# Softmax numerators written to SBUF, looser waits on the scores, and five convolution taps and a gate projection put later

**Profile.** One profiled execution on the slowest core, in us unless ns is written; L12 is line 12 of the kernel. 1 busy time (PEld: TensorE's weight loads), 2 busy tenths in 40 slices (PEclk: granted clock), 3 DMA queues, 4 the chain that ended last, 5 costly groups with the idle time before them and its releaser, 6 DMA issues.

```text
span 913.0 us, 18225 instructions
## 1 busy us (share of the span) xinstructions
PE 876.7 (96%) x7019; PEld 844.9 (93%) x7019; DVE 546.9 (60%) x1553; ACT 481.3 (53%) x921; POOL 620.9 (68%) x274
## 2 busy tenths in 40 slices
PE   7999899998998899999999999999999999999995
PEld 7999899988997789999999998888999999999995
DVE  5987647772244734445337998766556666641165
ACT  6755455553444446555564566655564444544451
POOL 3899645555885635554877799444577888888980
PEclk9999989999999999999999999999999999999997
DMA  8667533332665324434565567442365666666621
GB/s 323 181 217 212 178 93 93 94 93 73 185 194 150 116 71 127 129 116 117 162 185 158 169 201 223 128 116 74 121 183 168 186 185 185 184 183 177 201 87 47
DMA packets 38534, 138.85 MB, mean 152 GB/s; under 512 B 4272, under 2 KB 4272, under 8 KB 38448
## 3 DMA queue, kind: packets, MB, share of 16 engines
q1 hardware_dynamic: 38448, 137.69, 49.9%
HBM read 136.63 MB, written 1.05 MB: 151 GB/s over the span
## 4 chain that ended last, share of the span: by engine, by line
PE 78%; POOL 4%; DVE 3%; issue 1%; ACT 1%; DVEq 0%; ACTq 0%
PE ps L548 21%; PE ps L549 20%; PE ps L550 20%; POOL wl L509 4%; PE ps L864 1%; PE ps L573 1%; PE ps L743 1%; PE ps L745 1%; PE ps L581 1%; PE ps L888 1%; PE ps L659 1%; PE ps L765 1%; PE ps L641 1%; PE ps L642 1%; PE ps L555 1%
## 5 line engine op out<-in xcount | busy, mean ns | idle before, releaser
L509 POOL TENSOR_TENSOR wl<-raw,wh 128x1024 fp32r<-128x1024 f32 x254 | 609.5, 2421 | 251.2 <-ACT wh L980 251.2
L548 PE MATMUL ps<-uh,wh 128*128 128x256 f32 x1248 | 354.8, 284 | 6.2 <-DVE ul L1474 2.6
L549 PE MATMUL ps<-ul,wh 128*128 128x256 f32 x1248 | 350.2, 281 | 0.0
L550 PE MATMUL ps<-uh,wl 128*128 128x256 f32 x1248 | 350.0, 280 | 0.0
L980 ACT ACTIVATE wh<-raw 128x1024 fp32r<-128x1024 f32 x256 | 263.1, 1054 | 123.8 <-PE ps L550 120.6
L548 PEld LDWEIGHTS ps<-uh,wh 128*128 128x128 f32 x1248 | 235.8, 189 | 11.5 <-issue 3.3
L549 PEld LDWEIGHTS ps<-ul,wh 128*128 128x128 f32 x1248 | 236.0, 189 | 0.0
L550 PEld LDWEIGHTS ps<-uh,wl 128*128 128x128 f32 x1248 | 235.7, 189 | 0.0
L1632 DVE TENSOR_TENSOR h<-ps,h 128x256 f32<-128x256 f32 x32 | 13.6, 424 | 118.3 <-PE ps L550 118.2
L549 PE MATMUL ps<-ffl,wh 128*128 128x256 f32 x176 | 49.3, 280 | 0.0
L548 PE MATMUL ps<-ffh,wh 128*128 128x256 f32 x176 | 49.1, 279 | 0.0
(11 more groups left out here) (360 smaller groups left out, 1777.9 us busy)
## 6 DMA issues: line engine op xcount, KB each, us to landing
raw<-slabs SPq DMA_DIRECT2D x256, 512.0 KB, 3.7
h<-x_fm SPq DMA_DIRECT2D x4, 256.0 KB, 5.8
out_fm<-outb SPq DMA_DIRECT2D x4, 256.0 KB, 2.1
cst<-shape_consts SPq DMA_DIRECT2D x1, 768.0 KB, 8.2
vec<-vectors SPq DMA_DIRECT2D x1, 303.5 KB, 4.1
pin<-p_fm SPq DMA_DIRECT2D x1, 256.0 KB, 4.1
```

The source lines that it names most:

```text
L509: nc.gpsimd.tensor_tensor(wl[:, s % PART_RING, :], raw[:, s % RAW_RING, :], wh[:, s % PART_RING, :].bitcast(f32), ALU.subtract).then_inc(s ...
L548: nc.tensor.matmul(res, w_h, a_h, start=first, stop=False)
L549: nc.tensor.matmul(res, w_h, a_l, start=False, stop=False)
L550: ins = nc.tensor.matmul(res, w_l, a_h, start=False, stop=last)
```

**Starting point.**

| what | value |
|---|---|
| time, median of 3 | 914.81 us (914.54 to 915.01) |
| profiled execution: time, span | 914.81 us, 913.0 us |
| TensorE matmul busy | 876.7 us (96%) |
| VectorE busy | 546.9 us (60%) |
| ScalarE busy | 481.3 us (53%) |
| GpSimd busy | 620.9 us (68%) |
| share of the ending chain on TensorE | 78% |
| granted TensorE clock, mean | 0.984 |

**Computes.**

```python
s = jnp.where(key_pos[None, :] <= q_pos[:, None], s, -jnp.inf)
p = jax.nn.softmax(s, axis=-1)
return jnp.einsum('bhqk,bkhd->bqhd', p.astype(v.dtype), v)
...
y = lax.conv_general_dilated(x, w[:, None, :], window_strides=(1,), padding=[(k - 1, 0)],
                             dimension_numbers=('NWC', 'WIO', 'NWC'), feature_group_count=x.shape[-1])
```

**Change tried.** The exponentials of both attentions are written to `pn` and `npn` in SBUF, and the scaling is done in place there. The next scores into a bank wait for the exponential (`prob`, `nprob`) rather than for the scaling. ScalarE waits for the transpose that last read the tile, as VectorE did before. In the second attention five steps of the convolution are taken from ahead of one gate's evacuation and done behind the first unit's scaling. On TensorE the last gate projection ahead of the units comes behind the convolution's mean, and on VectorE its evacuation behind the centring.

```diff
             def scores(hd):
                 wait(pe, "act_evac", freed[jobs[f"qn{hd}"].out][1])
-                wait(pe, "prob_norm", hd - 1)
+                wait(pe, "prob", hd - 1)
...
             def unit_scores(x):
-                wait(pe, "nprob_norm", x - 1)
+                wait(pe, "nprob", x - 1)
...
-                    wait(pe, "prob_norm", MLA_H)
+                    wait(pe, "prob", MLA_H)
...
             unit_scores(1)
-            project(f"mg{GATES_BEFORE[7]}", u, u_lo)
             cmp_transpose(0)
             conv_mean()
+            project(f"mg{GATES_BEFORE[7]}", u, u_lo)
             unit_transpose(0)
...
             def prob(hd):
                 act.wait_ge(sem("max"), hd + 1)
+                wait(act, "prob_tr", hd - 1)
...
-                    ins = nc.scalar.activation(o[:, c], o[:, c], ACT.Exp, bias=nm[:, hd % 2, b:b + 1], scale=s,
+                    ins = nc.scalar.activation(pn[:, hd % 2, c], o[:, c], ACT.Exp, bias=nm[:, hd % 2, b:b + 1], scale=s,
...
             def nprob(x):
                 act.wait_ge(sem("nmax"), x + 1)
+                wait(act, "nprob_tr", x - 1)
...
-                    ins = nc.scalar.activation(o[:, c], o[:, c], ACT.Exp, bias=nnm[:, x % 2, b:b + 1],
+                    ins = nc.scalar.activation(npn[:, x % 2, c], o[:, c], ACT.Exp, bias=nnm[:, x % 2, b:b + 1],
...
             def prob_scale(hd):
-                wait(dve, "prob_tr", hd - 1)
-                ts(pn[:, hd % 2, 0:P], PS_S[hd % 2][:, 0:P], rr[:, hd % 2, 0:1], None, ALU.mult)
-                ts(pn[:, hd % 2, P:3 * P], PS_S[hd % 2][:, P:3 * P], rr[:, hd % 2, 1:2], None, ALU.mult)\
+                ts(pn[:, hd % 2, 0:P], pn[:, hd % 2, 0:P], rr[:, hd % 2, 0:1], None, ALU.mult)
+                ts(pn[:, hd % 2, P:3 * P], pn[:, hd % 2, P:3 * P], rr[:, hd % 2, 1:2], None, ALU.mult)\
...
-            conv31(21)
+            conv31(16)
             take_gate(GATES_BEFORE[3])
...
             def nprob_scale(x):
-                bank = PS_S[x % 2]
-                inverse = bank[:, 3 * P:3 * P + TB]
-                link(nc.vector.reciprocal(inverse, nrs[:, x % 2, :]))
+                link(nc.vector.reciprocal(nrr[:, x % 2, :], nrs[:, x % 2, :]))
                 col = (1 + ty) * 8 + g * NSA_J + j
-                link(tt(nrr[:, x % 2, :], inverse, gates[:, :, col], ALU.mult))
-                wait(dve, "nprob_tr", x - 1)
-                ts(npn[:, x % 2, 0:P], bank[:, 0:P], nrr[:, x % 2, 0:1], None, ALU.mult)
-                ts(npn[:, x % 2, P:3 * P], bank[:, P:3 * P], nrr[:, x % 2, 1:2], None, ALU.mult)\
+                link(tt(nrr[:, x % 2, :], nrr[:, x % 2, :], gates[:, :, col], ALU.mult))
+                ts(npn[:, x % 2, 0:P], npn[:, x % 2, 0:P], nrr[:, x % 2, 0:1], None, ALU.mult)
+                ts(npn[:, x % 2, P:3 * P], npn[:, x % 2, P:3 * P], nrr[:, x % 2, 1:2], None, ALU.mult)\
...
             take_gate(GATES_BEFORE[6])
             cmp_weights(0)
             nprob_scale(0)
+            conv31(len(taps))
             nsa_max(1)
-            take_gate(GATES_BEFORE[7])
             nprob_scale(1)
             conv_centre()
+            take_gate(GATES_BEFORE[7])
```

**Effect.** New time over old: 1.0144, so slower.

The changed kernel takes 927.81 us, median of four runs (925.94 to 929.04), against 914.81 us before: 13.0 us slower, ratio 1.0144 with a 95% interval of 1.0131 to 1.0158. The prediction had 918.8 us, 916.4 to 920.6. One more run of the kernel before took 2114.07 us; it is not among the three of the table, and nothing shown here explains it. The profiled execution of the changed kernel took 923.9 us, less than each of its 22 other executions on record (925.94 to 929.43): it reached the same scores (unit 1) at 564.49 us instead of 569.08, 4.6 us earlier, and 3.4 us of that lead was there at a projection's second matmul, which starts at 286.76 instead of 290.16 us, ahead of the first changed instruction. From those scores to its end it lost 922.1 - 913.0 + 4.6 = 13.7 us, which fits the runs. So the loss is looked for behind 564 us.

What follows compares the result with a forecast made beforehand. TensorE was taken to bound the changed stretch. Idle time of 4.6 us less 0.4 us for quicker scaling gave 4.2 us, about 4.0 with 0.2 us from looser waits: 918.8 us, range 916.4 to 920.6 us.

Steps and rivals of the forecast that it cites:

- the scaling in SBUF: In the attention, scaling from SBUF instead of PSUM is quicker and may return up to 0.4 us.
- the looser waits: Attention scores wait less and banks free sooner; with scaling off PSUM, at most 1 us, counted as about 0.2 us.
- In the first attention TensorE hardly waits: From 330 to 660 us, both layers' attention: longest TensorE waits 1.2 us for GpSimd's low weight parts, 0.5 us for VectorE.
- TensorE idles 4.6 us ahead of the mean: Before the second attention, TensorE is free at 569.87 us, but the mean needs the last tap at about 574.5 us.
- The mean takes 1.73 us and the projection 3.02 us behind that, as before: After the idle time both keep their old durations, so the transposes begin at about 579.3 us, 4.6 us later.
- TensorE can't win the loss back behind that point: Behind the delayed probability transposes TensorE hardly waits, so the 4.6 us delay stays.
- The other side: Hidden stalls in 16 heads and 16 units shorten by 0.2 us each, 6.4 us: 912.4 us; chance of faster 0.08.

**Why the prediction had the side right and the size wrong.**

**The main cause.** The change made the kernel 13.0 us slower (927.81 against 914.81 us), where 918.8 us were predicted. The loss comes from two parts, each of which costs by itself; the runs of one part alone are compared with runs of the kernel before beside them, 914.28 us. Putting the exponentials into SBUF and scaling them there costs 8.5 us (922.75 us alone, the order left as it was), because in the second attention VectorE's SBUF scaling lasts until GpSimd's running subtraction has ended, up to 2.51 us instead of 0.35, and TensorE waits for the result (5.7 us in three waits) and then runs at the lower clock for a while (granted clock 0.84 from 600 to 620 us, 1.00 before). With GpSimd's subtraction cut from 1024 to 32 columns in that stretch, that kernel took 914.02 us. Putting the mean ahead of the gate projection and five convolution taps later costs 6.2 us (920.49 us alone): TensorE waits 4.1 us ahead of the mean and then runs at the lower clock. The sum of 14.7 us can't be told from 13.0 us within the spread of the runs.

- **The prediction counted the scaling in SBUF as a gain of up to 0.4 us, and the looser waits as one of about 0.2, since TensorE hardly waited for either: wrong, and the step that failed most.** The median did fall, from 476 to 348 ns for 256 columns. But the step priced the instruction alone. GpSimd's subtractions of 2.4 us each ran among the units, and an operand moved from PSUM to SBUF made VectorE meet them. The loss was 8.5 us where 0.6 us were counted as a gain. That a scaling that is off TensorE's path can come onto it was left out. Before, the second scaling of a unit ended between 0.25 and 5.2 us ahead of the transposes that need it, and in the three units for which TensorE later waited that margin was 0.81, 0.25 and 1.32 us, less than the 2 us and more by which a scaling was stretched.
- **In the first attention TensorE hardly waits, so next to nothing is won or lost: right in the time, by luck in the timing.** With the change in the 16 heads alone the kernel took 914.14 us against 914.28. But the scaling there is spared only because it ends just ahead of GpSimd's subtraction, by 0.5 to 0.6 us in most heads; the prediction did not look at GpSimd.
- **TensorE idles 4.6 us ahead of the mean, as the five taps take 2.05 us behind the first scaling and no projection covers them: right.** With the order alone changed, the mean began 573.40 - 568.74 = 4.7 us after the start of the last matmul ahead of the idle stretch, and the five taps took 573.34 - 571.30 = 2.04 us. The prediction had only the mean ahead of the projection; the transpose of the compressed weights (`cpn`) stands there too. 1.43 us of the idle time were a wait for these weights, and 2.68 us a wait for the taps. The whole change had 1.44 + 3.78 = 5.2 us, as a product that GpSimd held up (1.46 us instead of 0.16) came ahead of the taps.
- **The mean takes 1.73 us and the projection 3.02 us behind that, as before: mis-sized.** With the order alone changed they took 3.2 and 3.9 us. The granted clock was 0.83 from 560 to 580 us instead of 1.00: TensorE fell to the lower of its two levels (1.2 instead of 2.4 GHz) in the waits, and came back only during the projection. So the order cost 6.2 us, where the prediction had 4.6, or 4.0 after its gains.
- **TensorE can't win the loss back behind that point: right.** With the order alone changed, the first unit's transposes and the kernel's end came about equally late (5.9 and 5.8 us in the profiled executions).
- **The other side, that the looser waits shorten hidden stalls in the heads and units by 6.4 us: not borne out.** With GpSimd's subtraction cut short and the order of before, the looser waits and the scaling in SBUF left the time where it was (914.02 us, ratio 0.9993, interval 0.9983 to 1.0002).

**What to carry to other kernels.**

Before an operand of VectorE is moved from PSUM to SBUF, look at what GpSimd does in the same stretch: an instruction that is faster by itself can be held up for as long as a GpSimd instruction lasts, and a timeline shows it as one instruction with very different durations, ending with GpSimd's. If a scaling stands between two TensorE steps, compare its longest duration, and not its mean, with the margin that TensorE leaves it: here 0.25 to 5.2 us. And when a projection that covers a wait is moved, count the idle time and then the slower matmuls behind it: here 4.1 us of waits cost 6.2 us.

**What the hardware showed that was not expected.**

- Two columns are enough to be held up: the product of 128 x 2 elements from two SBUF tiles took up to 1.46 us instead of 0.16. Before, its one input was in PSUM, and it took 0.16 us in all 16 units. Not everything in SBUF is held up: the reciprocal just ahead of it in the changed kernel, 128 x 2 elements from one SBUF tile to another, took at most 0.17 us, also at 611.19 us, while GpSimd's subtraction ran.
- VectorE can be held up twice in a row. At 611.39 us of the changed kernel the product waited for the first of two subtractions, GpSimd's next one came in ahead of the scaling, and that lasted until 615.18 us: 3.8 us for two instructions that take 0.45 us together.
- The same scaling was held up by GpSimd in three of the 16 units of the second attention and in none of the 16 heads of the first, where GpSimd was busy 39.07 of the 70 us from 330 to 400 us. What decided here is when the two start in the repeating pattern, and not how busy GpSimd is.
- With the order alone changed, two waits of 1.43 and 2.68 us with one transpose between them were followed by matmuls at half the rate. A wait of 1.53 us in the kernel with the SBUF scaling alone was not: three transposes behind it took 0.55 us. The Trainium skill, "TensorE: Matmul & The Clock Gate", section "HAM oscillation — how this bites in real kernels", warns of gaps in TensorE's work in the middle of a kernel for this reason; the trace agrees, with 3.78 us for a mean that took 1.89. The clock also fell without such a wait: with the change in the 16 heads alone the granted clock was 0.97 and 0.94 in the two stretches of 20 us from 560 to 600 us, though TensorE was busy in all of both. Shortly before that it had done 16 matmuls of one column each, in 1.84 us; in the kernel before the same matmuls took as long and the clock stayed at 1.00.
- Open stays why the profiled execution of the changed kernel was ahead by 3.4 us before it came to any changed instruction.
